# Embeddings and the final norm taken chunk by chunk in a fused two-block kernel

### Which function is being tuned?

```python
def rms_norm_2(x, g):
    xf = x.astype(jnp.float32)
    y = xf * lax.rsqrt(jnp.mean(xf * xf, axis=-1, keepdims=True) + RMS_EPS)
    return (y * g.astype(jnp.float32)).astype(x.dtype)

    for i in range(DEPTH_2):
        h = h + 0.5 * swiglu(rms_norm_2(h, ffn1_norm[i]), ...)
        ...                                    # layer 0: recurrent mixer, layer 1: pooling mixer
        h = h + 0.5 * swiglu(rms_norm_2(h, ffn2_norm[i]), ...)
        gate = jax.nn.sigmoid(rms_norm_2(h, ple_norm[i]) @ ple_w_gate[i])
        h = h + gate * (p[i].astype(h.dtype) @ ple_w_proj[i])
    return rms_norm_2(h, final_norm)
```

### What was edited?

In the embedding the ScalarE root (with its table loaded by a dummy operation ahead of it) comes before the splits of the next weights instead of behind them; VectorE copies the spread root before its next splits; TensorE spreads the root halfway through gate product 2. Each chunk of the next input is scaled (embedding 0) or multiplied by the final gain (embedding 1) as soon as its x is added, where before all chunks waited for the whole embedding; the split of the third unit of the next feed-forward stands behind all chunks. VectorE's multiply-and-add of gate pairs 1 and 2 stands behind the scaling of gate pair 3. In the tail, the chunks are transposed with the gain alone, the squares are summed by TensorE chunk by chunk instead of GpSimd, and the root multiplies the transposed output as ScalarE (tokens 0 to 127) and VectorE (tokens 128 to 255) copy it out; the output leaves in four pieces of 256 KB. GpSimd's clear of an experts' weight buffer goes ahead of the sum of squares before it, and its buffer moves to the start of the scratch area.

```diff
@@ -338,8 +338,9 @@
         pt = p_t.rearrange("p (b h t) -> p b h t", b=3, h=HEADS)
 
         spot[0] = 0
+        other_w = scratch(PER_BUFFER)
+        moe_c = scratch(M_END)
         chosen = [scratch(KD * SET).rearrange("p (k n) -> p k n", k=KD) for _ in range(2)]
-        moe_c = scratch(M_END)
         gated_hot = [scratch(TT * SET).rearrange("p (t n) -> p t n", t=TT) for _ in range(2)]
         hidden_t = [scratch(2 * TURN).rearrange("p (k n) -> p k n", k=2) for _ in range(2)]
         hidden = [hid[:, n, 0:2 * P] for n in range(2)]
@@ -358,7 +359,6 @@
         route_c = var[:, 0:NR]
         TURN_BANK = (5, 7, 6, 0)
         index_f = scratch(TURNS)
-        other_w = scratch(PER_BUFFER)
         with nc.sbuf_tensor("index_i", [P, TURNS], I32) as index_i:
             pass
         count, m_e, end_e, first_e = (x[:, 0, :] for x in (m_all, blk, end_all, place))
@@ -471,11 +471,13 @@
                     L.wait_ge(attn.pe.sem, attn.pe.at("w_q" if j == E["w_q"] else "v1"))
                 L.dma_start(raw[i % N_RAW][:, 0:k * width], a["stream"][i, :, 0:k * width]
                             ).then_inc(raw_in[i % N_RAW].sem, raw_in[i % N_RAW].up(i, 16))
-            for t in range(TT):
-                L.wait_ge(tail.act.sem, tail.act.at(("y", t, 1)))
-                L.dma_start(out[t * P:(t + 1) * P, :], y_tok[:, t, :]).then_inc(
-                    out_done.sem, out_done.up(t, 16))
-            L.wait_ge(out_done.sem, 16 * TT)
+            for t, half in ((0, 0), (1, 0), (0, 1), (1, 1)):
+                who = tail.act if t == 0 else tail.dve
+                L.wait_ge(who.sem, who.at(("y", t, half)))
+                L.dma_start(out[t * P:(t + 1) * P, half * 512:(half + 1) * 512],
+                            y_tok[:, t, half * 512:(half + 1) * 512]).then_inc(
+                    out_done.sem, out_done.up((t, half), 16))
+            L.wait_ge(out_done.sem, 16 * 2 * TT)
 
 
         def tensor_program(T_):
@@ -489,7 +491,7 @@
                 T_.wait_ge(hi_made.sem, hi_made.at(i))
                 T_.wait_ge(lo_made.sem, lo_made.at(i))
 
-            def column_product(key, b, width=CW, chunks=KD, wait_x=None):
+            def column_product(key, b, width=CW, chunks=KD, wait_x=None, halfway=None):
                 i = E[key]
                 await_split(i)
                 wh, wl = split_view(i)
@@ -502,6 +504,8 @@
                         last = product3(pair(b)[0:m, m0 // P, :],
                                         (wh[:, k, m0:m0 + m], wl[:, k, m0:m0 + m]),
                                         (a_hi[:, k, :], a_lo[:, k, :]), k == 0, k == chunks - 1)
+                    if halfway and m0 == 0:
+                        halfway()
                     m0 += m
                 last.then_inc(w_used.sem, w_used.up(i))
 
@@ -1055,8 +1059,7 @@
                 two_column_products((name, "gate", 0), (name, "gate", 1), 0, 1, wait_x)
                 T_.wait_ge(st.pool.sem, st.pool.at(("x", KD - 1)))
                 sums_of_squares(st, "x", 3)
-                column_product((name, "gate", 2), 2)
-                spread_root(st, "x", 3)
+                column_product((name, "gate", 2), 2, halfway=lambda: spread_root(st, "x", 3))
                 T_.wait_ge(st.dve.sem, st.dve.at(("x", "rstd")))
                 column_product((name, "gate", 3), 3)
 
@@ -1158,17 +1161,21 @@
 
 
             st = tail
-            T_.wait_ge(st.pool.sem, st.pool.at(("x", KD - 1)))
-            sums_of_squares(st, "x", 0)
-            spread_root(st, "x", 0)
-            T_.wait_ge(st.dve.sem, st.dve.at(("y", KD - 1)))
-            for t in range(TT):
-                for half in range(2):
-                    b = 1 + 2 * t + half
-                    for k in range(4):
-                        last = T_.transpose(bank[b][:, k * P:(k + 1) * P],
-                                            normed[:, 4 * half + k, t * P:(t + 1) * P], ident)
-                    last.then_inc(st.pe.sem, st.pe.up(("y", t, half)))
+            for k in range(KD):
+                T_.wait_ge(st.dve.sem, st.dve.at(("y", k)))
+                half = k // 4
+                for t in range(TT):
+                    last = T_.transpose(bank[2 * half + t][:, k % 4 * P:(k % 4 + 1) * P],
+                                        normed[:, k, t * P:(t + 1) * P], ident)
+                if k % 4 == 3:
+                    last.then_inc(st.pe.sem, st.pe.up(("y", half)))
+                T_.wait_ge(st.act.sem, st.act.at(("x", "sq", k)))
+                for t in range(TT):
+                    last = T_.matmul(bank[4][:, t:t + 1],
+                                     dense_squares[:, k, t * P:(t + 1) * P], ones[:, 0:1],
+                                     start=k == 0 and t == 0, stop=k == KD - 1,
+                                     skip_group_check=True)
+            last.then_inc(st.pe.sem, st.pe.up(("x", "sum")))
 
 
         def scalar_program(S):
@@ -1477,17 +1484,23 @@
                     S.wait_ge(st.dve.sem, st.dve.at("pT"))
                     hi(st, "p_hi", KD + k, pT[:, k, :])
 
-            def embedding(layer):
+
+            def embedding(layer, chunk):
                 st, name = ple[layer], f"ple_{layer}"
                 ahead((name, "gate", 0))
+                prepare(ACT.Sqrt)
+                root(st, "x")
                 ahead((name, "gate", 2))
-                root(st, "x")
                 for j in range(4):
                     if j == 3:
-                        ahead((name, "gate", 3))
+                        chunk(0)
+                        chunk(1)
                     g = sg[:, 2 * j:2 * j + 2, :]
                     S.wait_ge(st.dve.sem, st.dve.at(("gate", j)))
                     S.activation(g, g, ACT.Sigmoid).then_inc(st.act.sem, st.act.up(("gate", j)))
+                for k in range(2, KD):
+                    chunk(k)
+                ahead((name, "gate", 3))
 
             def last_unit(name):
                 return lambda: S.wait_ge(w_used.sem, w_used.at(E[name, "unit", N_FF - 1]))
@@ -1584,10 +1597,16 @@
                           lambda: S.wait_ge(w_used.sem, w_used.at(E["lru_out", KR // 2 - 1])))
             feed_forward("ffn2_0", lambda m: scaled_split(ple[0], m, last_unit("ffn2_0")),
                          lambda: turn_p(ffn["ffn2_0"]))
-            embedding(0)
-            scaled_splits(ffn["ffn1_1"],
-                          lambda k: S.wait_ge(ple[0].dve.sem, ple[0].dve.at(("xT", k // 2))),
-                          lambda: S.wait_ge(w_used.sem, w_used.at(E["ple_0", "gate", 3])))
+            def after_embedding(k):
+                st = ffn["ffn1_1"]
+                S.wait_ge(st.dve.sem, st.dve.at(("h", k)))
+                if k == 0:
+                    S.wait_ge(w_used.sem, w_used.at(E["ple_0", "gate", 3]))
+                hi(st, "h_hi", k, normed[:, k, :])
+                for n in {1: (0, 1)}.get(k, (k,) if k else ()):
+                    square(st, xT, n)
+
+            embedding(0, after_embedding)
             feed_forward("ffn1_1", lambda m: scaled_split(pool_mix, m, last_unit("ffn1_1")))
 
 
@@ -1609,18 +1628,19 @@
                           lambda: S.wait_ge(w_used.sem, w_used.at(E["pool_w"])))
             feed_forward("ffn2_1", lambda m: scaled_split(ple[1], m, last_unit("ffn2_1")),
                          lambda: turn_p(ffn["ffn2_1"]))
-            embedding(1)
-
-            for k in range(KD):
-                S.wait_ge(ple[1].dve.sem, ple[1].dve.at(("xT", k // 2)))
+            def last_chunk_of_x(k):
+                S.wait_ge(tail.dve.sem, tail.dve.at(("y", k)))
                 square(tail, xT, k)
+
+            embedding(1, last_chunk_of_x)
+            prepare(ACT.Sqrt)
             root(tail, "x")
-            for t in range(TT):
-                for half in range(2):
-                    S.wait_ge(tail.pe.sem, tail.pe.at(("y", t, half)))
-                    S.activation(y_tok[:, t, half * 512:(half + 1) * 512],
-                                 bank[1 + 2 * t + half][:, :], ACT.Copy).then_inc(
-                        tail.act.sem, tail.act.up(("y", t, half)))
+            S.wait_ge(tail.dve.sem, tail.dve.at(("x", "roots")))
+            for half in range(2):
+                S.wait_ge(tail.pe.sem, tail.pe.at(("y", half)))
+                S.activation(y_tok[:, 0, half * 512:(half + 1) * 512], bank[2 * half][:, :],
+                             ACT.Copy, scale=roots2[:, 0:1]).then_inc(
+                    tail.act.sem, tail.act.up(("y", 0, half)))
 
 
         def vector_program(V):
@@ -2184,12 +2204,11 @@
                     lo(st, "p_lo", KD + k, pT[:, k, :], "p_hi")
                 st.dve.counts["p_lo", 1] = st.dve.n
 
-            def embedding(layer):
+            def embedding(layer, chunk):
                 st, name, before = ple[layer], f"ple_{layer}", ffn[f"ffn2_{layer}"]
                 d = st.dve
                 ahead((name, "gate", 0))
                 sum_squares_start(st, "x", KD, 3)
-                ahead((name, "gate", 2))
```

(58 more changed lines are left out.)

### What did one profiled run look like?

The page is one execution under the profiler, slowest core; times in us unless marked ns, Lnnn a source line. Parts: engine busy times, 40 slices in busy tenths (PEclk is TensorE's granted clock), DMA queues, the critical chain, the costliest instruction groups (busy, mean ns, idle before and its releaser), DMA issues.

```text
span 1568.2 us, 23295 instructions
## 1 busy us (share of the span) xinstructions
PE 1406.2 (90%) x9593; PEld 1129.0 (72%) x9593; DVE 921.5 (59%) x1482; ACT 669.1 (43%) x993; POOL 126.2 (8%) x142
## 2 busy tenths in 40 slices
PE   5797687899989899999893899999799998999995
PEld 2774447454545488889893888889688888888884
DVE  3514334522232378876865778865778767788663
ACT  2432252111111255555356455554555556455542
POOL 1001102011111010001000100000100004000001
PEclk8888778799999999999997899999899999999997
DMA  7341266599999645546620445555345554455520
GB/s 297 147 161 55 109 277 272 217 417 396 410 389 399 268 183 189 199 177 238 239 81 27 148 162 205 191 188 188 122 162 188 188 188 161 162 195 188 190 106 27
DMA packets 48749, 317.79 MB, mean 203 GB/s; under 512 B 9923, under 2 KB 9924, under 8 KB 11396
## 3 DMA queue, kind: packets, MB, share of 16 engines
q1 hardware_dynamic: 42464, 307.12, 51.8%
q0 software_dynamic: 4704, 4.58, 0.9%
q10 hardware_dynamic: 1476, 4.61, 0.8%
HBM read 359.26 MB, written 1.05 MB: 230 GB/s over the span
## 4 chain that ended last, share of the span: by engine, by line
PE 81%; DVE 6%; DMA 6%; ACT 4%; issue 2%; POOL 1%; ACTq 0%; POOLq 0%; DVEq 0%
PE psum L511 32%; PE psum L512 16%; PE psum L911 7%; DMA arena<-in_experts_gate_up,index_i 4%; PE psum L484 4%; PE psum L485 3%; PE psum L486 3%; PE psum L943 2%; DVE w_lo L1637 2%; PE psum L581 2%; PE psum L702 1%; PE psum L1078 1%; PE psum L893 1%; PE psum L956 1%; DMA raw<-in_stream 1%
## 5 line engine op out<-in xcount | busy, mean ns | idle before, releaser
L511 PE MATMUL psum<-a_both,w_hi 128*128 128x512 f32 x1408 | 503.5, 402 | 7.6 <-DVE a_both L1684 7.6
L1637 DVE TENSOR_TENSOR w_lo<-raw,w_hi 128x2048 fp32r<-128x2048 f32 x168 | 382.0, 2286 | 136.6 <-ACT w_hi L1187 136.6
L512 PE MATMUL psum<-a_both,w_lo 128*128 128x256 f32 x1408 | 397.4, 282 | 0.0
L1187 ACT ACTIVATE w_hi<-raw 128x2048 fp32r<-128x2048 f32 x168 | 317.0, 1901 | 49.6 <-PE psum L486 43.9
L511 PEld LDWEIGHTS psum<-a_both,w_hi 128*128 128x128 f32 x1408 | 267.2, 190 | 74.6 <-issue 9.1
L512 PEld LDWEIGHTS psum<-a_both,w_lo 128*128 128x128 f32 x1408 | 268.9, 191 | 0.1
L511 PE MATMUL psum<-h_all,w_hi 128*128 128x512 f32 x704 | 244.6, 392 | 0.0
L484 PE MATMUL psum<-a_both,w_hi 128*128 128x256 f32 (+1 forms) x560 | 166.0, 296 | 49.9 <-issue 20.8
L512 PE MATMUL psum<-h_all,w_lo 128*128 128x256 f32 x704 | 197.0, 280 | 0.0
L485 PE MATMUL psum<-a_both,w_hi 128*128 128x256 f32 (+1 forms) x560 | 163.8, 292 | 0.0
L486 PE MATMUL psum<-a_both,w_lo 128*128 128x256 f32 (+1 forms) x560 | 163.3, 292 | 0.0
(11 more groups left out here) (347 smaller groups left out, 1688.8 us busy)
## 6 DMA issues: line engine op xcount, KB each, us to landing
raw<-in_stream SPq DMA_DIRECT2D x191, 1024.0 KB, 4.8
expert_w<-in_experts_gate_up SPq DMA_DIRECT2D x64, 1024.0 KB, 10.3
expert_w<-in_experts_down SPq DMA_DIRECT2D x32, 1024.0 KB, 11.9
arena<-in_bands ACTq DMA_DIRECT2D x1, 3840.0 KB, 13.8
expert_w<-in_taps SPq DMA_DIRECT2D x1, 2048.0 KB, 8.3
arena<-in_x SPq DMA_DIRECT2D x1, 1024.0 KB, 6.1
out<-arena SPq DMA_DIRECT2D x2, 512.0 KB, 2.6
raw<-in_stream SPq DMA_DIRECT2D x1, 768.0 KB, 6.0
```

The costliest lines, as they stand in the source:

```text
L511: T_.matmul(bank[b][:, :], wh, x, start=first, stop=False, skip_group_check=True)
L512: return T_.matmul(bank[b][:, 0:T], wl, x[:, 0:T], start=False, stop=last, skip_group_check=True)
L1187: S.activation(w_hi[n % N_SPLIT][:, 0:size], raw[i % N_RAW][:, 0:size], ACT.Copy).then_inc(hi_made.sem, hi_made.up(i))
L1637: V.tensor_tensor(w_lo[n][:, 0:size], raw[i % N_RAW][:, 0:size], w_hi[n][:, 0:size].bitcast(F32), ALU.subtract).then_inc(lo_made.sem, lo_m ...
```

### What were the times without the change?

| | |
|---|---|
| median of 3 runs | 1565.97 us (1564.42 to 1570.62) |
| profiled execution, its own time | 1569.87 us |
| span of its profile | 1568.2 us |
| granted TensorE clock, mean of the span | 0.937 |
| TensorE matmul busy | 1406.2 us (90%) |
| VectorE busy | 921.5 us (59%) |
| ScalarE busy | 669.1 us (43%) |
| GpSimd busy | 126.2 us (8%) |
| DMA | 317.79 MB, mean 203 GB/s |

### Did it help?

The edit saved 1.4% of the run time.

The changed kernel takes 1549.64 us (median, 1548.18 to 1552.29), against 1568.3 us (1564.42 to 1574.95) of the kernel before in the same comparison: a ratio of 0.9863, 95% interval 0.9836 to 0.989.

A forecast was written before the change was run, and what follows sets the result against it. TensorE was taken to bound the kernel (90% busy), so its waits count: about 10 us at embedding 0 and 10.5 in the tail, in all 20.5, take 1565.97 to 1545.5 us, range 1538 to 1553.

The forecast's parts named there:

- embedding 0: At embedding 0, root first and one chunk scaled beforehand were to remove waits, about 10 us in sum.
- The tail: From last gate to end of span, 23.3 us were to become some 14, with the halfway spread about 10.5 us less.
- the gap ahead of gate product 3: In embedding 0, with the root first, gate product 3 was to follow without a gap, 5 us less.
- the better clock: In embedding 0, gate product 3 was to run at a better clock, saving about 2 us of 8.3.
- a next feed-forward that starts as soon as one chunk is scaled: Behind embedding 0, it was to start about 1.5 us after gate product 3 instead of 4.6, 3 us less.
- the root's halfway spread: Counted with the tail, spreading the root halfway was to give about 1 us more.
- The last sum: In the tail, the last square and its sum were to need about 1.5 us.
- the store: At the end of the tail, the store was to need 2.7 us.
- The moved clear: GpSimd's clear of an experts' weight buffer, moved ahead of a sum of squares, was counted as nothing.
- the way to a slower result: Strongest counter-case: more than 20 us given back, ending near 1574 us; slower had a chance of 0.03.
- a next feed-forward starved by the third unit's late split: Part of the slower case: the third unit's split, behind all chunks, starves the feed-forward after embedding 0; no separate size.
- a clear that delays the norm ahead of the experts: Part of the slower case: GpSimd's moved clear delays the norm ahead of the experts; no separate size.

### Why was the prediction right, and where its terms were off?

The forecast was 1545.5 us (1538 to 1553), 20.5 us less; measured are 1549.64 us and a ratio of 0.9863, 18.7 us less by the medians and 21.4 by the two profiled spans. The direction and the range held. **The main cause is embedding 0: 11.6 of the 21.4 us, because the root no longer stands behind ScalarE's and VectorE's weight splits and the next feed-forward starts on its first chunk. The tail gave 8.1 us, and a clear on GpSimd that the forecast took for nothing about 3.** The rest of the span was 1.4 us longer.

**Embedding 0, forecast 10 us, measured 11.6: the mechanism was right.** The forecast gave 5 us to the gap ahead of gate product 3, 2 us to the better clock under it and 3 us to a next feed-forward that starts as soon as one chunk is scaled. TensorE's timeline of the kernel before, start us, us, and in brackets the idle time:

```profile
1102.94 0.70 PE L570 MATMUL psum<-stat,ones 128*128 128x256 f32 x2 [0.69 <-DVE stat L1668]
1107.67 0.58 PE L484 MATMUL psum<-a_both,w_hi 128*128 128x256 f32 x1 [4.04 <-DVE stat L1679]
...
1120.68 0.77 PE L511 MATMUL psum<-a_both,w_hi 128*128 128x512 f32 x1 [5.07 <-DVE a_both L1684]
...
1134.18 0.50 PE L551 MATMUL psum<-ones,dense_squares 128*128 128x1 f32 x4
```

The root was spread at 1102.94, after a wait of 0.69 us, but the last gate product (gate product 3) waited 4.04 us more, to 1107.67, for VectorE, which made two weight subtractions before it copied the spread root. The next feed-forward waited 5.07 us for its input. Now the changed kernel:

```profile
1097.06 0.59 PE L574 MATMUL psum<-stat,ones 128*128 128x256 f32 x2
...
1107.76 0.47 PE L515 MATMUL psum<-a_both,w_hi 128*128 128x512 f32 x1 [1.48 <-DVE a_both L1704]
...
1120.42 0.50 PE L555 MATMUL psum<-ones,dense_squares 128*128 128x1 f32 x4
...
1121.34 0.47 PE L515 MATMUL psum<-a_both,w_hi 128*128 128x512 f32 x1 [0.42 <-DVE w_lo L1657]
```

The spread falls inside gate product 2, product 3 follows without a gap and ends near 1106.3 (1107.76 less the wait), and the next product comes 1.48 us later. Counted from the variance, the multiply-add on VectorE that begins the root (1096.42 before, 1094.28 now), gate product 3 ends about 7.2 us sooner (forecast 5 for the gap and 2 for the clock), the next feed-forward starts 10.8 us sooner (24.26 us before, 13.48 now; forecast 10), and its sum of squares comes 11.6 us sooner (37.8 us behind the variance, now 26.1). The clock is in the rows: windows of 5 us with the busy time of TensorE, its weight loads, VectorE, ScalarE and GpSimd, then the granted clock as a share of 2.4 GHz. Before:

```profile
1105.00:1110.00 5.00, 2.33 (x11) 2.33 (x12) 4.76 (x7) 1.26 (x2) 0.00 (x0) 0.53 0.76 280
...
1120.00:1125.00 5.00, 4.32 (x13) 3.76 (x14) 4.89 (x10) 3.45 (x12) 3.90 (x5) 0.50 0.09 34
```

After:

```profile
1105.00:1110.00 5.00, 2.93 (x19) 2.29 (x17) 4.86 (x11) 2.26 (x6) 1.04 (x1) 1.00 0.78 301
1110.00:1115.00 5.00, 4.93 (x27) 4.16 (x28) 4.86 (x12) 2.40 (x8) 3.21 (x4) 1.00 0.01 3
```

Before, TensorE fell to 1.2 GHz (0.53, later 0.50) after each of the two waits, once under gate product 3 and once under the first products of the feed-forward. After, the waits are 1.48 us and, ahead of the product at 1110.07, 0.66 us, and the clock stays at 2.4 GHz (1.00).

**The parts of it need each other, which the forecast did not say.** The stretch from the root of embedding 0 to that of the pooling mixer, the next feed-forward included, is 221.40 us before and 209.79 now. With the root's order alone put back (kernel 1558.25 us, 0.9908 of the kernel before) it took 217.57 us, with the chunks and the third unit's split alone put back (1556.07 us, 0.9883) 217.50. Undone alone they cost 7.8 and 7.7 us, together they bring 11.6. These are single traces; where embedding 0 is programmed alike, the stretch differs by 0.5 to 0.8 us between traces. With the root early, VectorE sets the pace: its splits move from the time in which TensorE waited anyway to behind the root. With the root early and the chunks late, moving the third unit's split (on VectorE one subtraction of 2.28 us) behind the chunks shortened the stretch by 3.55 us, to 213.95, in one run of 1555.3 us; taking the chunks as they come brought the remaining 4.16 us. The moved multiply-and-add of gate pairs 1 and 2 was not put back by itself.

**The tail, forecast 10.5 us with the root's halfway spread, measured 8.1: the step that was mis-sized.** The forecast allowed some 14 us from the scaling of the last gate to the end (its terms add up to 14.2, which is 9.1 and not 9.5 us less than the 23.3 before), and it is 16.0 (1530.79 to 1546.8). VectorE, TensorE and the store queue of the changed kernel:

```profile
1530.79 0.69 DVE L2217 TENSOR_TENSOR arena<-psum,stat 128x512 f32<-128x512 f32 x1 [3.36 <-PE psum L488]
...
1537.05 0.61 DVE L2421 TENSOR_SCALAR normed<-xT,vec 128x256 f32<-128x256 f32 x2
1540.28 0.16 DVE L1671 TENSOR_SCALAR vec<-psum 128x2 f32<-128x2 f32 x1 [2.62 <-PE psum L1174]
...
1541.70 1.41 DVE L2431 TENSOR_SCALAR arena<-psum,vec 128x512 f32<-128x512 f32 x2
```

```profile
1538.22 0.85 PE L1174 MATMUL psum<-ones,dense_squares 128*128 128x1 f32 x4
...
1539.39 0.85 PE L1174 MATMUL psum<-ones,dense_squares 128*128 128x1 f32 x4
```

```profile
1542.41 1.81 SPq L477 DMA_DIRECT2D out<-arena  x4
```

Adds and gains take 6.9 us (1530.79 to 1537.66, where the last gain ends; forecast 7), the root 1.4 (to 1541.70; 1.5), the copies 1.4 (to 1543.11; 1.5). Two terms were short. The last sum was put at 1.5 us behind the last gain and ends 2.6 behind it: TensorE needs 1.17 us for a chunk's transposes and sums (1538.22 to 1539.39), at the lower clock, while VectorE brings one every 0.99 us (two, 1535.07 to 1537.05), so it runs behind. Before the clock fell, TensorE took about 0.75 us for such a chunk (1534.42 to 1535.17). Windows of the changed kernel, columns as above:

```profile
1531.00:1536.00 5.00, 3.53 (x24) 2.56 (x23) 4.86 (x11) 2.20 (x6) 0.00 (x0) 1.00 0.00 0
1536.00:1541.00 5.00, 4.24 (x22) 4.16 (x22) 2.01 (x7) 2.60 (x6) 0.00 (x0) 0.52 0.00 0
```

The clock is 1.00 up to 1536, a stretch in which TensorE was busy for 3.53 of 5 us and paused for 0.30 to 0.66 us between chunks, and 0.52 behind it. And the store was put at 2.7 us behind the last copy, as with two pieces, and takes 3.7: the four issues, one after the other on one queue, take 1.81 us from 1542.41, so the last of them begins only at 1543.8, 0.7 us behind the end of the last copy, and its piece then takes 3.0 us to land (2.6 us before). No run put the two-piece store back by itself. With the old tail put back (squares summed by GpSimd, root multiplied in ahead of the transposes, two stores; kernel 1557.33 us, 0.9892 of the kernel before), the stretch from the root of embedding 1 to the end took 35.44 us, against 28.05 with the new and 36.17 in the kernel before. The 0.7 us between 35.44 and 36.17 fit the halfway spread: with the root's order alone put back the stretch was 1.0 us longer than in the changed kernel.

**The moved clear, forecast nothing, measured about 3 us: the step that failed.** The forecast counted it as nothing and gave no reason. VectorE in the kernel before:

```profile
265.83 0.16 DVE L1658 TENSOR_TENSOR vec<-vec 128x2 f32<-128x2 f32 x1
266.02 4.25 DVE L1660 TENSOR_SCALAR vec<-vec 128x2 f32<-128x2 f32 x1
```

GpSimd at the same time:

```profile
265.03 5.22 POOL L2447 MEMSET arena<- 128x6144 f32 x1 [4.03 <-PE psum L564]
294.41 1.08 POOL L2455 DMA_INDIRECT arena<-in_experts_gate_up,index_i  x1 [24.16 <-DVE arena L2048]
```

A multiply-add of two elements a partition, part of the root ahead of the experts, took 4.25 us and ended when GpSimd's clear of 5.22 us did (265.03 to 270.25); the two-input products beside it took 0.16 us. The whole routing chain to the first gather of expert weights stood behind it. In the changed kernel the clear runs at 218.67, within 16.14 us in which VectorE has nothing to run:

```profile
218.67 5.24 POOL L2478 MEMSET arena<- 128x6144 f32 x1
...
291.23 1.08 POOL L2487 DMA_INDIRECT arena<-in_experts_gate_up,index_i  x1 [29.33 <-DVE arena L2068]
```

The gather is issued 25.34 us behind the variance of this root (265.89; before, 265.00) instead of 29.41, 4.07 us sooner, and the stretch to the next feed-forward is 3.07 us shorter. With the clear alone put back, the operation took 4.25 us, the gather came at 29.42 again and the stretch was 300.89 us, while in five traces with the clear moved it was 294.55 to 296.60; the time, 1553.15 us or 0.9857 of the kernel before, is too coarse to show it. With the clear of the kernel before cut into eight pieces at its old place, the operation took 0.44 us and the stretch 295.75. So what holds VectorE is the GpSimd instruction that runs. The Trainium skill, SBUF — State Buffer, Who interferes with whom, says that VectorE in a mode that uses both its ports and GpSimd lock one shared pair for a whole instruction, that `tensor_scalar` can enter that mode, and that two-input operations contend only with a GpSimd instruction that reads. The trace agrees in what it can show: the multiply-add was held to the end of the clear (4.25 us), and the two-input products beside this clear, which only writes, were not (0.16 us). The ports and the mode themselves stand in no trace.

That the forecast lay close to the time is in part luck: the clear's 3 us, which it did not have, made up for the 2.4 us that the tail was short of. Of the way to a slower result that it named, a next feed-forward starved by the third unit's late split cost 0.42 us of TensorE's waiting (1120.92 to 1121.34) and no more; the other half, a clear that delays the norm ahead of the experts, did not come, as the clear ended 26 us before GpSimd's next sum.

### What carries over to other kernels?

When TensorE waits for a chain of tiny operations, put that chain ahead of the bulk work in every engine's program that it passes, and then look which engine's queue sets the pace next: here the bulk work moved onto VectorE's path, and moving the root paid in full only with work handed over by chunks and the splits that are not yet needed put last. That nothing waits for the result of a long clear on GpSimd does not make it free: look at what VectorE does in the same microseconds, and put the clear where VectorE is not on the path, or cut it into pieces. In a tail, price TensorE at the clock that it will have there, and count the issues of a store that is cut into pieces.

### What did the runs show of the hardware that was not expected?

A VectorE multiply-add on 128 x 2 elements took 0.17 us alone, 4.25 us beside one GpSimd clear of 6144 columns and 0.44 us beside one cut into pieces of 768, while two-input operations on the same small tiles kept their 0.16 us.
